# Two positions moved in a hand-written order: the S5 parameter preparation and the two halves of an S5 step

### Which function is being tuned?

```python
# layer 0
h = rmsnorm(x, g);  proj = h @ w_in                      # RG-LRU branch, gate, queries, keys, values
x = x + concat(rg_lru(...) * gelu(gate), attention(...)) @ w_out
x = x + square(relu(rmsnorm(x) @ w_up)) @ w_down         # MLP 0
# layer 1
u = rmsnorm(x, g2)
lam_bar = exp(lam * step);  b_bar = (lam_bar - 1) / lam * b   # 64 complex states per group of 16 channels
h[t] = lam_bar * h[t-1] + b_bar @ u[t];  y = Re(c @ h) + d * u
val, gate = split(gelu(y) @ w_glu);  x = x + val * sigmoid(gate)
x = x + square(relu(rmsnorm(x) @ w_up)) @ w_down         # MLP 1
```

### Which lines change?

Two places. `prepared_at(c)` becomes 2 + 43c/15, rounded down: 2, 4, 7, 10, 13, 16, 19, 22, 24, 27, 30, 33, 36, 39, 42, 45. So c = 0 to 3 come two pairs earlier on PE (and on ACT and DVE, which use the same table), c = 4 to 11 one pair earlier, c = 12 to 15 stay. POOL's row has no place in the table and does not move. And in the S5 loop on PE, `s5_out(c - 1)` stands ahead of `s5_in(c + 1)` instead of behind it. No instruction is added or removed but loop bookkeeping.

```diff
         def prepared_at(c):
-            return 4 + 41 * c // 15
+            return 2 + 43 * c // 15
...
             for c in range(1, KC):
+                s5_out(c - 1)
                 if c + 1 < KC:
                     s5_in(c + 1)
-                s5_out(c - 1)
                 if c >= 8:
                     glu_piece(c - 8)
```

### What did one profiled run look like?

How to read it: one execution, slowest core, us unless ns; L and a number is a source line. 1 busy time by engine, 2 the same in 40 slices (tenths; PEclk the granted TensorE clock), 3 DMA queues, 4 the chain that set the end, 5 groups by cost and what they waited for, 6 DMA issues and landing times.

```text
span 2123.1 us, 38021 instructions
## 1 busy us (share of the span) xinstructions
PE 2038.8 (96%) x13955; PEld 1761.2 (83%) x13955; DVE 1344.0 (63%) x1515; ACT 941.0 (44%) x1244; POOL 722.4 (34%) x1084
## 2 busy tenths in 40 slices
PE   8989699999999999999986999999999999999998
PEld 7778588888887888888875888888888888888887
DVE  6876667755665576566656766676556656655653
ACT  6345544444443444444451254444444444444443
POOL 2152126888988888860233411100000000000000
PEclk9989899999999999999997999999999999999999
DMA  7534475666665665676784665556565555655664
GB/s 216 164 102 130 116 201 182 196 196 208 207 197 191 193 210 188 218 229 216 259 257 155 199 198 179 181 182 191 187 182 184 191 185 177 196 184 177 194 188 130
DMA packets 374602, 399.99 MB, mean 188 GB/s; under 512 B 23152, under 2 KB 367488, under 8 KB 370400
## 3 DMA queue, kind: packets, MB, share of 16 engines
q1 hardware_dynamic: 366912, 371.77, 56.5%
q0 software_dynamic: 5216, 24.52, 3.8%
q10 hardware_dynamic: 2368, 2.24, 0.3%
HBM read 371.87 MB, written 25.17 MB: 187 GB/s over the span
## 4 chain that ended last, share of the span: by engine, by line
PE 75%; POOL 14%; DVE 4%; issue 3%; ACT 2%; DMA 1%; ACTq 0%; DVEq 0%; POOLq 0%
PE ps L600 46%; PE ps L602 23%; POOL t L1895 1%; PE px L882 1%; POOL t L1894 1%; DVE Wl L1286 1%; POOL stg L1896 1%; POOL t L1893 1%; POOL stg L1897 1%; POOL t L1892 1%; PE px L864 1%; ACT Wh L964 1%; PE ps L901 1%; DMA raw<-in_w_out_e_dram 1%; POOL t L1869 1%
## 5 line engine op out<-in xcount | busy, mean ns | idle before, releaser
L600 PE MATMUL ps<-A,Wh 128*128 128x512 f32 x5152 | 1815.7, 401 | 21.9 <-DVE A L1610 17.7
L602 PE MATMUL ps<-A,Wl 128*128 128x256 f32 x5152 | 1397.9, 282 | 0.0
L1286 DVE TENSOR_TENSOR Wl<-raw,Wh 128x1024 fp32r<-128x1024 f32 x660 | 834.8, 1277 | 607.5 <-ACT Wh L964 600.9
L600 PEld LDWEIGHTS ps<-A,Wh 128*128 128x128 f32 x5152 | 953.5, 189 | 235.5 <-issue 21.6
L964 ACT ACTIVATE Wh<-raw 128x1024 fp32r<-128x1024 f32 x660 | 689.2, 1057 | 788.2 <-PE ps L602 511.7
L602 PEld LDWEIGHTS ps<-A,Wl 128*128 128x128 f32 x5152 | 977.1, 190 | 29.2
L1786 POOL TENSOR_TENSOR sq<-xT 128x512 f32 (+1 forms) x24 | 31.2, 1299 | 335.3 <-DVE xT L1711 152.8
L1122 ACT ACTIVATE A<-cross 128x512 f32 (+1 forms) x64 | 40.4, 632 | 204.3 <-DVE cross L1626 204.3
L1357 DVE TENSOR_TENSOR cross<-ps,cross 128x512 f32<-128x512 f32 x163 | 111.3, 683 | 9.4 <-ACT cross L968 9.2
L968 ACT ACTIVATE cross<-ps 128x512 f32<-128x512 f32 x165 | 95.9, 581 | 12.7 <-PE ps L600 9.6
L1629 DVE TENSOR_TENSOR A<-cross,A 128x512 f32 (+1 forms) x64 | 47.1, 737 | 57.4 <-ACT A L1122 57.4
(11 more groups left out here) (310 smaller groups left out, 1261.8 us busy)
## 6 DMA issues: line engine op xcount, KB each, us to landing
raw<-in_w_up_dram SPq DMA_DIRECT2D x256, 512.0 KB, 3.9
raw<-in_w_down_dram SPq DMA_DIRECT2D x256, 512.0 KB, 4.6
raw<-in_w_glu_dram SPq DMA_DIRECT2D x64, 512.0 KB, 4.6
raw<-in_w_in_e_dram SPq DMA_DIRECT2D x52, 512.0 KB, 3.8
raw<-in_w_out_e_dram SPq DMA_DIRECT2D x32, 512.0 KB, 4.5
s_params<-stg POOLq DMA_DIRECT2D x16, 1024.0 KB, 5.4
slot<-s_params SPq DMA_DIRECT2D x16, 1024.0 KB, 6.2
xin<-in_x_dram SPq DMA_DIRECT2D x4, 512.0 KB, 7.9
```

The lines of the kernel that those rows point to most:

```text
L600: wide = lambda: mm(ps[:, b + t, :], Wh[:, s, c, cols], A[:, k, :], start=(n == 0), stop=(n == KC - 1))
L602: half = lambda: mm(ps[:, b + t, 0:L], Wl[:, s, c, cols], A[:, k, 0:L], start=False, stop=False)
L1286: tt(Wl[:, s], raw[:, s], Wh[:, s].bitcast(F32), ALU.subtract).then_inc(lo_split, 1)
```

### How fast was the old version?

| | |
|---|---|
| median of 3 runs | 2131.59 us (2124.87 to 2132.34) |
| the profiled execution | 2124.87 us |
| its span, first to last instruction | 2123.1 us |
| PE busy, share of the span | 96% |
| DVE, ACT, POOL busy | 63%, 44%, 34% |
| mean granted TensorE clock | 0.983 |

### Faster or slower?

Run time went up by 2.2%.

The changed kernel takes 2177.35 us in the median of 4 runs (2176.15 to 2180.62), against 2130.72 us before. The ratio is 1.0224, with a 95% interval of 1.021 to 1.0236: 2.2% slower, 46.6 us by the medians. The profiled execution took 2180.11 us, with a span of 2178.3 against 2123.1.

The account below looks back on a forecast made before the run. PE, busy 96% of the span, was taken as the bound, with waits for POOL's `bp` and before `s5_in`. Part 1's 14 us plus part 2's 37.5 made 51.5 on the 2131.6 median: 2183 us, range 2162 to 2208.

Parts of the forecast that it names:

- part 1: Preparation in MLP 0: PE stalls for `bp` at c = 0 and 1, none at c = 8; 14 us slower, 10 to 20.
- part 2: S5 loop: each turn one chain of 7.4 us, not 5.0, plus clock falls; 37.5 us slower, 27.5 to 62.
- the rival that had it low in nearly all turns: S5 loop: PE's clock stays low in nearly all turns, 76 us slower in all, 2208; chance 0.13.
- The cheap preparation: MLP 0: POOL hides the earlier preparation, stall some 5 us as before, part 1 near 0, 2169 in all; chance 0.12.
- The `slot` rival: S5 loop: the wait for `slot` sets the turn, 16.8 us go; 2129, or 2119 with cheaper part 1; chance 0.07.

Follow-up runs that it names:

- the table alone: Kernel before with only `prepared_at(c)` changed to 2 + 43c/15, S5 loop as before: ratio 1.0024 (1.0011 to 1.0036), 5.1 us slower.

### Why was the prediction right, and where it was not?

**The total** came out at 2177.35 us where 2183 was forecast, in the range of 2162 to 2208, slower as forecast. Its two terms were off in opposite directions, part 1 too dear and part 2 too cheap, so that it came this close is in part luck.

**Part 2, the mechanism and the price at full clock: shown.** The turn was to be 7.4 us and is 7.3. The chain was to be `s5_out`, `s5_in`, rotate, scan with nothing beside it, and turning DVE's order round, which cuts it, gave back 53 us. GLU pieces and DVE's splits of weights fit beside it as said: the turns with a piece are 7.3 us too. The wait of `s5_in` for "issue" within the loop is gone.

**Part 2, the clock: mis-sized.** I took four turns at half clock, 10 us. By the starts of `s5_out` the first eight turns of the profiled execution took 8.6 to 10.1 us each, together 74.7 where eight turns at full clock are 58.6. One of the later ones took 8.9, and behind the last turn the clock fell once more, for 1.3 us. That is 18.9 us above full clock. The other 26.7 of the 45.6 us by which the stage is longer are the longer turn itself, forecast as 27.5. My reason, that the gaps of the later turns are like those of before, held for the later turns (0.94 in the second stretch) and not for the first eight, seven of which have 3.85 us of idle time. There the clock fell again in almost every turn; over these eight turns:

```profile
1142.30:1217.00 74.70, 45.48 (x906) 43.96 (x906) 29.71 (x40) 9.34 (x21) 19.51 (x21) 0.74 0.44 139
```

The Trainium skill (TensorE: Matmul & The Clock Gate, section "Loop structure matters more than you think") says that a long wait between all bursts leaves the engine cold. These runs agree in part: 0.74 over these turns, and 0.97 instead of 0.71 when the gaps were filled. But the clock did not stay low throughout, and the rival that had it low in nearly all turns (2208) is 31 us too high.

**Part 1, the mechanism: shown.** Two stalls, at c = 0 and 1, none at c = 8, no gain from the later steps on PE.

**Part 1, the size: too large, 14 us against 9.5 in the profiled execution and 5.1 (2.3 to 7.7) by the table alone, both below my own bounds of 10 and 20.** Four terms of it failed.

- The length of a pair. I divided the three pairs from c = 13 to 14 by three, 12.2 us, and so counted a step's preparation as part of each pair. Two intervals of the kernel before tell them apart; its rows at c = 2, 3 and 4:

```profile
453.40 0.45 PE L779 MATMUL px<-ident,bc 128*64 128x64 f32 x8
490.01 0.45 PE L779 MATMUL px<-ident,bc 128*64 128x64 f32 x8
515.49 0.45 PE L779 MATMUL px<-ident,bc 128*64 128x64 f32 x8
```

 The first is three pairs and one preparation, 36.6 us, the second two pairs and one, 25.5. A pair is 11.1 us and a preparation 3.2. By this PE comes 22.3 us earlier and not 24.4, and is late by 20.6 us at c = 1 instead of 22.8.
- The clock. I took 1.7 us of half clock behind each of two stalls, on top of the 17. But a PE that runs slowly behind its first stall only arrives later at the next: that part is inside the lateness and not on top of it. At c = 2 the PE of the changed kernel is 446.81 - (453.40 - 22.3) = 15.7 us behind one that never waits. Of these 8.3 and 2.9 are stall, 1.9 is half clock between the stalls and 2.7 half clock behind the second. The granted clock was half for 10.3 us, of which PE stood the first 4, and for 6.8 us:

```profile
372.90:383.20 10.30, 6.25 (x45) 5.54 (x46) 1.34 (x2) 0.63 (x1) 8.66 (x29) 0.50 0.14 46
407.10:413.90 6.80, 5.89 (x45) 5.20 (x45) 3.00 (x5) 0.63 (x1) 5.74 (x19) 0.50 0.37 120
```

- POOL's pace. In these stretches DVE is busy 13% and 44% of the time, and POOL is faster than beside a DVE at work. Its `bp` of c = 0 and c = 1 in the changed kernel, against the earlier trace rows:

```profile
376.18 0.72 POOL L1871 TENSOR_TENSOR bp<-t 128x256 f32<-128x256 f32 x1
406.25 1.71 POOL L1871 TENSOR_TENSOR bp<-t 128x256 f32<-128x256 f32 x1
```

 From one to the other it took 31.1 us where it had taken 36.5, also while PE was slow and not only while it stood. That is why the second stall was 3 us where I had expected 8. Up to the end of the second stall PE lost 8.3 + 1.9 + 2.9 = 13.1 of the 20.6 us, so POOL's hurry was worth 7.5 us, and I had taken 22.8 - 17 = 5.8.
- What it is compared with. The stall at c = 8 and the half clock behind it cost 4.7 + 1.5 = 6.2 us in the trace I read, and the wait was 7.1 to 7.2 in four later traces with the old table and 4.7 in a fifth. 15.7 - 6.2 = 9.5 us is the 9.5 us of the profiled execution; against a typical execution of before it is less. The start of the S5 stage shows it over more traces: 1121.8 to 1126.0 us in six with the old table, 1127.8, 1131.7 and 1133.0 in three with the new one. The means are 6.9 us apart, inside the interval of the table alone.

**A sentence of the prediction that the runs contradict:** "The later steps gain nothing else". For PE's own waits it is true. But without the later entries the same two early steps cost 13 us instead of 5. What the traces show of the reason is that POOL's `ct` then comes late: it waited 16.7 us for it, against 4.1 with the new table alone and 7.8 in the changed kernel. That POOL goes at its own pace, as the prediction had it, holds only until its lead meets this wait.

**The rivals.** The cheap preparation (2169) was the nearest on part 1 and missed the clock in part 2. The `slot` rival was right that the load set the old turn, as its landings show, and wrong that removing that wait would show: the chain behind it is longer. It needs DVE's order too, and with it the gain was there. Its sum was too good as well: of the 16.8 us, 6.7 are the wait before the very first `s5_in`, which the change leaves as it is; and with part 1 at nothing the sum gives 2115, not 2119.

### What carries over to other kernels?

When two engines take turns, an order in one queue cannot be judged without the order in the other: the same edit on PE cost 45 us with DVE's rotate first and brought 7.9 us with its scan first. Write down the circle of one turn, with what each engine has queued behind the instruction that waits, before moving a step. And a hand-written table that places one engine's work against another's has a demand on both sides; ask who waits for each of its instructions, find the engine that never waits, and don't let that one wait.

### What did the runs show of the hardware that was not expected?

- In eight turns, PE idle for 3.85 us in seven of them, the granted clock was at half slightly more of the time than at full (0.74 in the mean over 74.7 us), while gaps of 2.2 us with 5.1 us of work left it at 0.94, with two falls in 55 us. The first eight turns so cost 16 us beside the idle time itself.
- Filling the gap with 52 multiplies kept the clock up: 0.97 instead of 0.71 from 1145 to 1203 us. But in three of the first four turns PE then stood 1.0 to 1.5 us for "issue" in the middle of its work, and the fourth turn, 10.6 us, was longer than any without the filling.
- A store of 128 KB issued 0.5 us behind a load of 1 MB on the same queue landed 5.1 to 7.3 us after its issue, against 1.9 to 3.6 us when it was issued ahead of the load.
